# A decoder block with 32 experts: first loads interleaved by chunk, routing by token tiles, last products ahead of the last sums

**Profiler page.** How to read it: one execution, slowest core, us unless ns; L and a number is a source line. 1 busy time by engine, 2 the same in 40 slices (tenths; PEclk the granted TensorE clock), 3 DMA queues, 4 the chain that set the end, 5 groups by cost and what they waited for, 6 DMA issues and landing times.

```text
span 1168.5 us, 13000 instructions
## 1 busy us (share of the span) xinstructions
PE 1120.8 (96%) x5295; PEld 524.8 (45%) x5295; DVE 405.4 (35%) x624; ACT 243.3 (21%) x421; POOL 33.8 (3%) x44
## 2 busy tenths in 40 slices
PE   8999999999999999999999999999999999999997
PEld 7888788863333333333333333333333333333333
DVE  5766655751233222222222222222222222222223
ACT  6757566451011001000000000000000000000000
POOL 1001330200000000000000000000000000000000
PEclk9999999999999999999999999999999999999999
DMA  9653357789999999999999999999999999999996
GB/s 369 231 216 144 144 214 302 290 360 404 387 434 430 430 432 431 429 431 432 434 431 431 431 431 433 433 432 432 432 433 433 431 431 432 431 432 434 431 422 242
DMA packets 22750, 449.27 MB, mean 384 GB/s; under 512 B 2848, under 2 KB 4000, under 8 KB 6080
## 3 DMA queue, kind: packets, MB, share of 16 engines
q1 hardware_dynamic: 22576, 448.82, 91.1%
q10 hardware_dynamic: 144, 0.02, 0.0%
HBM read 447.78 MB, written 1.05 MB: 384 GB/s over the span
## 4 chain that ended last, share of the span: by engine, by line
PE 58%; DMA 38%; DVE 1%; ACT 1%; issue 1%; SPq 0%; DVEq 0%
DMA ring_b<-in_w_gate_up 27%; PE psum L1111 20%; PE psum L926 15%; PE psum L1127 11%; DMA ring_a<-in_w_gate_up 7%; DMA ring_b<-in_w_down_l 4%; PE psum L1082 3%; PE psum L1148 2%; DMA ring_a<-in_w_in_p 1%; PE psum L1088 1%; PE psum L1100 1%; PE psum L899 1%; PE psum L1093 1%; ACT stage_r L605 1%; PE psum L1119 1%
## 5 line engine op out<-in xcount | busy, mean ns | idle before, releaser
L1111 PE MATMUL psum<-ring_b,buffers 128*64 128x512 f32 x1632 | 371.7, 609 | 26.1 <-DMA ring_b<-in_w_gate_up 25.5
L1111 PEld LDWEIGHTS psum<-ring_b,buffers 128*64 128x64 f32 x1632 | 123.0, 139 | 250.2 <-issue 239.3
L1127 PE MATMUL psum<-ring_b,buffers 128*64 128x512 f32 x800 | 177.4, 595 | 0.7 <-DMA ring_b<-in_w_down_p 0.7
L1661 DVE SCALAR_TENSOR_TENSOR x_sb<-psum,wgt,x_sb 128x1024 f32<-128x1024 f32 x62 | 78.7, 1270 | 216.8 <-PE psum L1148 216.8
L926 PE MATMUL psum<-stage_r,model_r 128*128 128x512 f32 x576 | 139.1, 396 | 1.3 <-DVE stage_r L1438 1.0
L831 ACT ACTIVATE buffers<-buffers 128x512 f32<-128x512 f32 x32 | 20.1, 630 | 530.8 <-DVE buffers L1653 530.8
L926 PEld LDWEIGHTS psum<-stage_r,model_r 128*128 128x128 f32 x576 | 106.8, 188 | 26.5 <-issue 2.8
L1438 DVE TENSOR_TENSOR stage_r<-ring_a,stage_r 128x1024 fp32r<-128x1024 f32 x71 | 88.7, 1267 | 42.3 <-ACT stage_r L605 42.2
L1111 PE MATMUL psum<-ring_a,buffers 128*64 128x512 f32 x416 | 95.5, 613 | 8.2 <-DMA ring_a<-in_w_gate_up 8.2
L1127 PEld LDWEIGHTS psum<-ring_b,buffers 128*64 128x64 f32 x800 | 55.3, 137 | 104.5 <-issue 104.5
L1653 DVE TENSOR_SCALAR buffers<-psum 128x512 f32<-128x512 f32 x32 | 22.1, 691 | 216.5 <-PE psum L1111 216.5
(11 more groups left out here) (197 smaller groups left out, 710.6 us busy)
## 6 DMA issues: line engine op xcount, KB each, us to landing
ring_b<-in_w_gate_up SPq DMA_DIRECT2D x43, 4096.0 KB, 39.5
ring_b<-in_w_down_p SPq DMA_DIRECT2D x23, 4096.0 KB, 40.0
ring_a<-in_w_gate_up SPq DMA_DIRECT2D x12, 4096.0 KB, 38.8
ring_b<-in_w_gate_up SPq DMA_DIRECT2D x16, 2048.0 KB, 10.7
ring_a<-in_w_in_p SPq DMA_DIRECT2D x11, 2048.0 KB, 7.7
ring_a<-in_w_down_p SPq DMA_DIRECT2D x5, 4096.0 KB, 40.1
ring_a<-in_w_br_p SPq DMA_DIRECT2D x3, 2048.0 KB, 8.2
ring_b<-in_w_down_p SPq DMA_DIRECT2D x3, 2048.0 KB, 10.0
```

Of the source, the lines that this page charges most:

```text
L1111: last = mm(bank[SLOTS * side:SLOTS * (side + 1), :], xg[:, x_chunk(kc):x_chunk(kc) + SLOTS], w[:, c, col + 512 * side:col + 512 * (side + ...
L1127: last = mm(ps_y[SLOTS * half:SLOTS * (half + 1), :], hT_sb[:, P * c + SLOTS * k:P * c + SLOTS * (k + 1)], w[:, c, 512 * half:512 * (half ...
L1661: v.scalar_tensor_tensor(x3[:, t, :], src, wgt[:, bass.ds(e + E * t, 1)], x3[:, t, :], ALU.mult, ALU.add).then_inc(summed, 1)
```

**Old kernel.**

| | before |
|---|---|
| time, median of 3 runs (lowest, highest) | 1167.91 us (1167.73, 1169.81) |
| the profiled execution: its time, its span | 1170.27 us, 1168.5 us |
| PE busy, share of the span | 1120.8 us, 96% |
| DVE, ACT, POOL busy | 405.4, 243.3, 33.8 us |
| DMA: bytes, mean rate | 449.27 MB, 384 GB/s |
| chain that ended last | PE 58%, DMA 38% |

**Task.**

```python
h = rms_norm(x, g_mix)
u, v_s, q_b, k_b, v_b, q_m, gates = split(h @ w_in)      # 1024 -> 6144
x = x + (sig(g_a) * (A @ w_br_sgu) + sig(g_b) * (B @ w_br_moba) + sig(g_c) * (C @ w_br_mem)) @ w_out
xt = rms_norm(x, g_ffn)
logits = xt @ w_router + b_router                        # 32 experts
top_logit, top_e = top_k(logits, 4); w = softmax(top_logit)
for e in range(32):                                      # tokens that chose e
    glu, lin = split(xt[tok_e] @ w_gate_up[e] + b_gate_up[e])        # 1024 -> 2 x 1024
    y = (min(glu, 7) * sigmoid(1.702 * glu) * (clip(lin, -7, 7) + 1)) @ w_down[e] + b_down[e]
    x[tok_e] += w[tok_e, e] * y
```

**Patch.**

- The transposed x and the first weights (512 columns of `w_in`) come as one array with 768 columns for each 128-row chunk, in six loads into a buffer of their own; the first two steps are split into high and low parts chunk by chunk. The second weight chunk comes in two halves. The products that PE makes while it waits are of bfloat16 ones, 40 in place of 26 transposes.
- Before the experts, sums of squares, roots and the choice of experts go by the two tiles of 128 tokens; the scaled rows of tile 0 are made by GpSimd; the one-hot matrix is made in two halves; the gather for expert 0 makes the first 256 columns of each half ahead of the rest, in a bank of its own. The first refill of the ring is cut, with a quarter issued after 8 of expert 0's products.
- The last turn of the loop (five experts) is written out, and its last chunks are loaded and awaited by halves. The last down chunk is cut into 384 and 128 columns, all its products come before both sums, and the last store is issued by ScalarE.

The diff, cut to its core:

```diff
+        LAST_COLS = [(0, 384), (384, 128)]
...
+        LEAD = [(0, 1), (1, 2), (2, 3), (3, 4), (4, 6), (6, 8)]
...
-        LAST_PARTS = [(0, 0, 4), (0, 4, 8), (1, 0, 4), (1, 4, 6), (1, 6, 8)]
+        LAST_PARTS = [(0, 0, 4), (0, 4, 8), (1, 0, 4), (1, 4, 8)]
...
+        TAIL = range(chunk_at(E - 2, 0), chunk_at(E - 1, 1))
+        tail_in = {m: [sem(f"tail_in{m}_{half}") for half in range(2)] for m in TAIL}
...
-            sp.dma_start(x_raw[:, 0:2, :], x_t[:, 0:2, :]).then_inc(xt_in[0], 16)
-            sp.dma_start(first[:, 0:2, :], w_first[:, 0:2, :]).then_inc(step_in[0], 16)
-            sp.dma_start(x_raw[:, 2:4, :], x_t[:, 2:4, :]).then_inc(xt_in[1], 16)
-            sp.dma_start(first[:, 2:4, :], w_first[:, 2:4, :]).then_inc(step_in[1], 16)
-            sp.dma_start(x_raw[:, 4:8, :], x_t[:, 4:8, :]).then_inc(xt_in[2], 16)
-            sp.dma_start(first[:, 4:6, :], w_first[:, 4:6, :]).then_inc(step_in[2], 16)
-            sp.dma_start(first[:, 6:8, :], w_first[:, 6:8, :]).then_inc(ring_full[0], 16)
+            for (c0, c1), done in zip(LEAD, lead_in):
+                sp.dma_start(lead3[:, c0:c1, :], lead_t[:, c0:c1, :]).then_inc(done, 16)
...
-                    sp.wait_ge(x_sum, 1)
-                    sp.wait_ge(logits_done, 1)
+                    sp.wait_ge(x_sum, 2)
+                    sp.wait_ge(part_done, 2)
...
+                if n == 1:
+                    sp.dma_start(cube(slot(n), c)[:, 0:4, :], src[:, 0:4, :]).then_inc(second_in, 16)
+                    sp.dma_start(cube(slot(n), c)[:, 4:8, :], src[:, 4:8, :]).then_inc(ring_full[front_buffer(n)], 16)
+                else:
+                    sp.dma_start(cube(slot(n), c), src).then_inc(ring_full[front_buffer(n)], 16)
...
+                    if m == PAIRS and half == 0:
+                        sp.wait_ge(quarter_free, 1)
+                        a = slice(0, CHUNK // 2)
+                        sp.dma_start(pair(b)[:, a], src_early(m)[:, a]).then_inc(quarter_in, 16)
+                        a = slice(CHUNK // 2, CHUNK)
+                    sp.wait_ge(ring_free, 2 * (m - PAIRS) + half + 1)
+                    sp.dma_start(pair(b)[:, a], src_early(m)[:, a]).then_inc(pair_full[b], 16)
+
+            def half_loads(m, src):
+                for half in range(2):
                     sp.wait_ge(ring_free, 2 * (m - PAIRS) + half + 1)
                     a = slice(CHUNK * half, CHUNK * (half + 1))
-                    sp.dma_start(pair(b)[:, a], src_early(m)[:, a]).then_inc(pair_full[b], 16)
+                    sp.dma_start(pair(chunk_buffer(m))[:, a], src[:, a]).then_inc(tail_in[m][half], 16)
...
-            with sp.Fori(1, TURNS) as turn:
+            with sp.Fori(1, TURNS - 1) as turn:
                 for r in range(1, TURN + 1):
                     loads_of(turn, r)
-            sp.wait_ge(ring_free, 2 * (chunk_at(E - 1, 0) - PAIRS + 1))
-            sp.dma_start(pair(chunk_buffer(chunk_at(1, 0))), up_src(E - 1, 0)).then_inc(pair_full[chunk_buffer(chunk_at(1, 0))], 16)
+            for r in range(1, TURN + 1):
+                loads_of(TURNS - 1, r)
+            half_loads(chunk_at(E - 1, 0), up_src(E - 1, 0))
...
+            for q, t in ((0, 0), (0, 1), (1, 0)):
+                sp.wait_ge(summed, NT * E + NT * q + t + 1)
+                sp.dma_start(col_part(out[0][t * P:(t + 1) * P, :], q),
+                             col_part(x3[:, t, :], q)).then_inc(out_done, 16)
...
+            pool.wait_ge(x_rstd, 1)
+            pool.wait_ge(step_done, STEPS)
+            for half in range(2):
+                a = slice(512 * half, 512 * (half + 1))
+                nc.gpsimd.tensor_scalar(by_chunks(h2[:, 0, a]), by_rows(x3[:, 0, a]),
+                                        rstd[:, SS_X2SUM:SS_X2SUM + 1], None, ALU.mult).then_inc(h2_done, 1)
...
+            for m in range(2):
+                for c, x_done, w_done in ((0, first_x, first_hi), (1, raw_hi, hi_done)):
+                    kc = 2 * m + c
+                    act.wait_ge(lead_in[kc], 16)
+                    copy(hT[0][:, kc, :], x_raw[:, kc, :], scale=cols[:, G_MIX + kc:G_MIX + kc + 1]).then_inc(x_done, 1)
+                    copy(stages[m][0][:, c, :], w_raw[:, kc, :]).then_inc(w_done, 1)
...
+            def part_square(t, a, b, col):
+                nc.scalar.activation(junk[:, 1024 + 512 * t + a:1024 + 512 * t + b], x3[:, t, 512 + a:512 + b],
+                                     ACT.Square, accum_out=ss[:, SS_X2 + col:SS_X2 + col + 1]).then_inc(x_ss, 1)
+
+            def token_root(t):
+                act.wait_ge(x_sum, t + 1)
+                a = slice(SS_X2SUM + t, SS_X2SUM + t + 1)
+                nc.scalar.activation(rstd[:, a], ss[:, a], ACT.Sqrt, bias=eps[:, 0:1], scale=1.0 / D).then_inc(x_root, 1)
+
+            def parts_out(t):
+                act.wait_ge(part_done, t + 1)
+                copy(logit_sb[:, t * P:(t + 1) * P], pp[1][:, 512 * t:512 * t + P]).then_inc(part_out, 1)
 
             group_is_out(act, OUT_GROUP)
             for m in range(2):
                 batch_out((h2T[:, 2 * m:2 * m + 2, :], 0, 512, None))
-            for t in range(NT):
-                x_square(0, t)
             act.wait_ge(x_added, 1)
-            x_square(1, 0)
+            part_square(0, 0, 512, 1)
+            token_root(0)
             batch_out((h2T[:, 4:8, 0:P], 0, 512, None))
+            parts_out(0)
             act.wait_ge(x_added, 2)
-            x_square(1, 1)
-            batch_out((h2T[:, 4:6, P:2 * P], 0, 256, None))
-            def parts_out(t):
-                act.wait_ge(part_done, t + 1)
-                copy(logit_sb[:, t * P:(t + 1) * P], pp[1][:, 512 * t:512 * t + P]).then_inc(part_out, 1)
-
-            parts_out(0)
-            act.wait_ge(x_sum, 1)
-            nc.scalar.activation(rstd[:, SS_X2SUM:SS_X2SUM + NT], ss[:, SS_X2SUM:SS_X2SUM + NT], ACT.Sqrt,
-                                 bias=eps[:, 0:1], scale=1.0 / D).then_inc(x_root, 1)
+            part_square(1, 0, 256, 4)
+            act.wait_ge(x_added, 3)
+            part_square(1, 256, 512, 5)
             parts_out(1)
-            act.wait_ge(x_rstd, 1)
-            for t in range(NT):
-                for half in range(2):
-                    a = slice(512 * half, 512 * (half + 1))
-                    copy(by_chunks(h2[:, t, a]), by_rows(x3[:, t, a]),
-                         scale=rstd[:, SS_X2SUM + t:SS_X2SUM + t + 1]).then_inc(h2_done, 1)
+            token_root(1)
+            act.wait_ge(x_rstd, 2)
+            for half in range(2):
+                a = slice(512 * half, 512 * (half + 1))
+                copy(by_chunks(h2[:, 1, a]), by_rows(x3[:, 1, a]),
+                     scale=rstd[:, SS_X2SUM + 1:SS_X2SUM + 2]).then_inc(h2_late, 1)
...
-            tokens_out(0, 0)
+            act.wait_ge(gather_first, 1)
+            copy(xn[:, 0:256], ps_x[:, 0:256]).then_inc(xn_first, 1)
+            act.wait_ge(gathered, 1)
+            copy(xn[:, 256:512], ps_hT[:, 256:512]).then_inc(xn_out, 1)
+            act.wait_ge(st_done, 1)
+            copy(scatter[0], ps_s[:, 0:NT * P]).then_inc(st_out, 1)
...
+            act.wait_ge(summed, NT * E + 2 * NT)
+            act.dma_start(col_part(out[0][P:2 * P, :], 1), col_part(x3[:, 1, :], 1)).then_inc(out_done, 16)
...
+            def lead_step(i):
+                for c, w_done, x_left, w_left in ((0, first_hi, first_xlo, first_lo), (1, hi_done, raw_low, lo_done)):
+                    for a, b, ready in ((0, 0, w_done), (1, 0, x_left), (0, 1, w_left)):
+                        pe.wait_ge(ready, i + 1)
+                        for t in range(NT):
+                            last = mm(pp[C_QB % 2][:, 512 * t:512 * (t + 1)], hT[a][:, 2 * i + c, t * P:(t + 1) * P],
+                                      stages[i][b][:, c, :], start=(i == 0 and c == 0 and (a, b) == (0, 0)), stop=False)
+                last.then_inc(step_done, 1)
...
+            pe.wait_ge(ones_made, 1)
+            for _ in range(40):
+                mm(ps_o[:, 0:P], ones_b[:, :], ones_b[:, :], start=True, stop=True)
+            lead_step(0)
+            lead_step(1)
+            natural(C_QB, C_QB, hT, range(2, 4))
...
+                        if tail:
+                            pe.wait_ge(tail_in[chunk_at(e, k)][half], 16)
+                        cs = (0, 1)
+                        if isinstance(e, int) and e == 0 and k == 0 and half == 0:
+                            up_mms(k, half, chunk_buffer(m), (0,)).then_inc(quarter_free, 1)
+                            cs = (1,)
+                        up_mms(k, half, chunk_buffer(m), cs).then_inc(ring_free, 1)
...
+            pe.wait_ge(x_added, 3)
             tile_transposes(1, (6, 7))
             logit_parts(1, range(KC // 2))
+            pe.wait_ge(part_out, 1)
+            pe.wait_ge(fold_made, 1)
+            logit_sums(0).then_inc(logits_done, 1)
+            pe.wait_ge(h2t_half, 1)
+            logit_parts(1, (4, 5))
+            pe.wait_ge(h2t_half, 2)
```

(146 more changed lines are left out.)

174 lines of the change are left out of this document (89 added, 85 removed).

**After the run.** Run time stayed within half a per cent, down by 0.14%.

| | before | after |
|---|---|---|
| time, median of 20 runs each (lowest, highest) | 1168.63 us (1167.24, 1169.90) | 1166.22 us (1165.76, 1170.73) |
| ratio after to before, 95% interval | | 0.9986 (0.9980 to 0.9992) |
| the profiled execution: its time, its span | 1170.27 us, 1168.5 us | 1166.42 us, 1164.3 us |

The change makes the kernel faster by 2.4 us by the medians and by about 1.6 us by the ratio (1168.6 × 0.0014). The two profiled spans differ by 4.2 us, far more. The profile of before was taken on a long execution of it (1170.27 us beside a median of 1168.63 us), so it must not be read against the profile of after alone; a second profile of each kernel stands among the experiments.

What follows compares the result with a forecast made beforehand. The DMA queue's weight stream sets the pace from about 264 to 1153 us, so only an earlier stream or savings behind it count: 2 + 2 + 0.3 + 0.5 = 4.8 us, giving 1163.1 us, range 1160.3 to 1166.5 us.

Steps and rivals of the forecast that it cites:

- Start: At the first products: finer, joined loads start PE near 5.6 us and leave out part of its hold; 2 us.
- Routing: Ahead of expert 0: tiles bring the choice about 1 us earlier, a gather cut in two another 1 us.
- Quarter refill: At the ring's refill by expert 0: fills some of the idle queue, later loads still wait for PE; 0.3 us.
- So this carries through: Front behind the start: nearly gapless on PE, so the 2 us won at the start carries through.
- Written-out turn and half loads: In the last turn of the expert loop: the queue stays full either way; 0 us.
- End: At the last two sums: a narrow second part shrinks the last sum, but all products come first; 0.5 us.
- The rival of the forecast: Tail: 128-column products cost their weight loads, written-out code stalls engines, 1171 us; slower by over 0.2% had chance 0.04.

**Why the prediction was right and wrong.**

The change was forecast to gain 4.8 us and gained 1.6 us by the ratio of 0.9986 and 2.4 us by the medians (1168.63 to 1166.22 us); timed once more it gained 1.4 us by the ratio (0.9988) and 1.2 us by the medians. The direction and the place where it acts were right. The sum was two to three times too large, and the measured time lies 0.3 us inside the upper end of the range. The forecast gave 0.86 to a gain of over 0.2%; by the ratio it was 0.14%. The steps that failed are the sizes of start and routing, taken together as a 4 us earlier expert 0 where 2.3 us were measured, the end, which had no term for its stores, and the 0 for the written-out turn, which cost the stream 0.7 to 0.8 us. Each of the two kernels was profiled twice; where it matters, both pairs are given.

**Main cause of the gain.** The weight stream of the experts sets the pace from expert 0 on, at 432 GB/s from 700 to 900 us before and after, and it starts earlier because expert 0 does. In second profiles of both kernels expert 0 starts at 259.07 us before and at 256.74 us after. The kernel with the new start and the new routing but the old end took 1167.26 us beside 1168.17 us (ratio 0.9989), and the whole change beside it 1167.01 us (0.9988): start and routing carry all of it that can be measured.

**Start, forecast 2 us: too large, and the largest miss.** The first product did come near the forecast 5.6 us (5.90 us). But the hold behind the first products did not shrink: PE stood idle for 0.96 us there in the first profile of before and for 1.23 us in that of after. Two of four steps were done before the next chunks were there. ACT waited 0.84 us for them, and the splitting by ACT and DVE came on top, so that PE went on at 12.85 us. With the start alone the front ended 0.7 us earlier than in the second profile of before, in the kernels with start and routing 0.7 to 1.1 us, and in the first profile of the whole change 1.4 us. The forecast took part of PE's hold as gone; the loads' arrival keeps it.

**Routing, forecast 2 us: measured 1.35 us.** From the last residual add to the choice of experts the kernel took 5.14 us before (248.96 to 254.10 us) and 4.51 us after (247.25 to 251.76 us): 0.6 us won, where 1 us was forecast. From the choice to the first product of expert 0 it took 5.25 us before and 4.53 us after: 0.7 us won, where 1 us was forecast. The mechanism was right in both; the other half of the gather still runs on PE ahead of the transposes (the 16 products of the gather take 1.95 us, before 8 took 1.94 us).

**Quarter refill, forecast 0.3 us: not separated.** It fills most of the gap of the queue (share 0.06 before and 0.90 after from 262 to 264 us). With the routing and the refill alone expert 0 started 1.3 us earlier, the queue was 0.56 MB ahead at 700 us, which is 1.3 us at 432 GB/s, and the time fell by 0.7 to 1.0 us. Nothing beyond the routing's own lead is seen.

**"So this carries through": right for the bytes, not for each execution.** Start and routing together were forecast to bring expert 0 4 us earlier; it came 2.3 us earlier in second profiles. With whole 4 MB chunks and the last turn in the loop the queue then stayed 1.8 us ahead from 700 to 1140 us. What reaches the last products depends besides on when one chunk lands and what the clock does then. The second up chunk of expert 30 was taken up at 1105.78 us in the kernel before and at 1105.56 us in the one with new start and routing, though expert 0 had started 2.1 us earlier there. In both its products took 8.78 us in place of 7.09 us at a lower granted clock, and PE then worked without a gap to the last products, 43.6 us in all, so the end had to wait for PE. With the new start alone the clock did not fall at this chunk, and the same stretch took 42.5 us. In second profiles of before and after a lead of 2.3 us at expert 0 was 0.9 us at the first of the last products, and in the first ones 3.1 us became 4.1 us. So a loss on this way is not shown to belong to the change; the two profiles of the kernel before alone differ by 1.9 us at this point.

**Written-out turn and half loads, forecast 0: 0.7 to 0.8 us of the stream, not seen in the time.** The forecast had the queue full either way. It was full, but in the three profiles with the turn written out and its chunks loaded by halves it fell back by 0.30 to 0.35 MB against the kernel before from 700 to 1140 us. With the turn written out but whole loads it fell back by 0.14 MB, with the turn in the loop by 0.05 MB or less. Putting the last turn back into the loop with whole loads left the time at 1166.76 us (0.9987) beside 1167.01 us, so as a net value 0 fits. But it fits by an offset that the forecast did not name: the halves go with a later stream, and they let PE start on a chunk earlier, so that it is not PE that the last products wait for. That these two cancel in most executions is not shown.

The Trainium skill, "DMA: Bandwidth & Descriptors", section "Why a DMA increments its semaphore by 16 and not by 1", says that one load runs on up to 16 engines which finish independently, and that only the full count means that all of it has landed. No run here shows the engines one by one. What the traces show fits it: with the queue 0.8 MB ahead a chunk was taken up only 0.2 us earlier.

**End, forecast 0.5 us: nothing.** The order of the last products and the narrow second sum won more than forecast, 1.3 us from the first of the last products to the last sum's end (13.05 us before, 11.72 us after, in second profiles). The stores took 0.8 us of it back: from the last sum to the end of the span 4.3 us before and 5.1 us after, and the slowest store took 4.6 us from issue to landing in place of 3.5 to 3.8 us. The forecast had no term for them. Whether the narrow rows of 128 columns or the issue from ScalarE cost that was not separated. The kernel before with the new end alone took 1169.13 us beside 1168.03 us (ratio 1.0008, 0.9999 to 1.0017). The rival of the forecast, 128-column products that cost so much that the tail loses, is not what happened: 32 of them took about 1.8 us (48 products in 4.55 us, less 2.75 us for the 16 of 384 columns).

The Trainium skill, "DMA: Bandwidth & Descriptors", section "Latency and other measured facts", puts the fixed cost of a DMA at about 2 us and says that it is smaller when the load on the memory is lighter. By that rule every one of the last stores pays such a cost, and the trace agrees in so far as none landed in under 2.6 us.

**What to carry to other kernels.**

Size a gain ahead of a long stream at the place where it is made, by the wait that stays: here finer loads brought the first product some 1.6 us earlier, and the hold behind it stayed. To see whether such a lead survives the stream, compare the bytes moved by a fixed time, since a single landing can be off by more than the gain. Then look at the last chunks for waits of PE and for gapless PE. When the last sum is made narrower, count the store behind it as well. Where an effect of 0.1% to 0.4% is sought, a single profile of each kernel misleads; take a second one of the kernel before first.

**What the runs showed of the hardware.**

With the queue full, waits for 4 MB chunks ended in steps of 9.7 us, even to about 0.1 us, from 600 to 1105 us in every profile of a kernel with its last turn in the loop. The offset of these steps against the start of expert 0 differed between executions: the same chunk (the second up chunk of expert 30) was taken up at 1104.51, 1105.56 and 1107.50 us in three kernels whose expert 0 had started at 256.60, 256.95 and 256.85 us. Rates read to 1 GB/s do not tell these apart, since 1 GB/s over 850 us is 2 us. By the bytes moved up to 1140 us (443.43, 443.22 and 442.98 MB) they were only 1.0 us apart. Of the delay of the last one, whose last turn is written out, 1.5 us came in one step, in which an instruction load fell; that the load caused it is not shown.

The granted clock fell for a part of one chunk's products in places right behind a wait of 1.9 to 2.1 us for DMA, and the 32 products then took 8.78 us in place of 7.09 us. It did not fall behind every such wait: with the new start alone a wait of 1.88 us was followed by 7.09 us. In the middle of the stream, where PE waits for weights anyway, the steps of the chunks behind it were the same with and without the fall. At the second up chunk of expert 30 it cost the end 1.1 us (43.6 us in place of 42.5 us to the last products).
